# Query rows spread to all partitions by DMA, in a hybrid attention step

## What was changed

The query rows of all three kinds now stand in one small buffer, `qrows` (72 partitions; forgetting queries on 0 to 7, nsa on 32 to 39, memory on 64 to 71), the last two filled in the middle stage. Each row is spread by a DMA from one partition of it to 128 partitions, issued by SyncE between its page loads. The diagonals, the products with ones and with the identity, and the copies are gone, and so are the column copies of the queries. One PSUM bank that they used becomes a second one for the branch products, the buffers for gate values grow from two to three, and the waits follow.

```diff
 project, SyncE:
                 for at in range(0, EARLY * PAGES, 2 * KR):
+                    if at % PAGES == 0:
+                        b = at // PAGES
+                        sp.wait_ge(q_rows, 1)
+                        if b >= 2:
+                            sp.wait_ge(k_times, (b - 1) * PER)
+                        sp.dma_start(qrow[b % 2][:, :], k.query_row("fox", b)).then_inc(q_in[b % 2], 16)
...
 project, TensorE and ScalarE:
-                            nc.tensor.matmul(tsp[:, 256:512], k.ident[0:NB, b:b + 1].to_broadcast([NB, P]),
-                                             qrows[:, half * 256:half * 256 + 256], start=True, stop=True).then_inc(q_spread, 1)
...
-                            nc.scalar.activation(qrow[b % 2][:, half * 256:half * 256 + 256], tsp[:, 256:512], ACT.Copy).then_inc(q_out, 1)
...
 middle:
+                sc.wait_ge(rows_turned, 1)
+                for at in (32, 64):
+                    nc.scalar.activation(k.qrows[at:at + NB, :], ps[4][at:at + NB, :], ACT.Copy).then_inc(rows_placed, 1)
...
+                for at, place in ((32, K_Q), (64, K_MQ)):
+                    for c in range(4):
+                        last = nc.tensor.matmul(ps[4][at:at + NB, c * P:(c + 1) * P], k.fm[:, place + c, T:TT], k.ident, start=True, stop=True)
+                last.then_inc(rows_turned, 1)
...
+                te.wait_ge(rows_placed, 2)
                 te.wait_ge(gate_row, 2)
...
-                nc.vector.tensor_copy(k.qn[:, :, :], k.fm[:, K_Q:K_Q + 4, T:TT].rearrange("p c b -> p b c"))
...
 sample_and_merge:
+        ER = 3
+        e = [spare[:, 512 * i:512 * i + 512] for i in range(ER)]
...
-        row_bank, stat_bank, sum_bank, fv_bank = ps[0:2], ps[2], ps[3], ps[4]
-        gate_bank, z_bank = ps[5:7], ps[7]
+        stat_bank, sum_bank, fv_bank = ps[2], ps[3], ps[4]
+        gate_bank, z_bank = ps[5:7], [ps[7], ps[0]]
...
+                def load_row(kind, b):
+
+                    if kind == "fox":
+                        after(sp, k_times, (b - EARLY) * GROUPS)
+                        sp.dma_start(qrow[:, 0, :], k.query_row("fox", b)).then_inc(fox_row_in, 16)
+                    elif kind == "nsa":
+                        after(sp, small_scored, b * 4)
+                        sp.dma_start(qrows_of["nsa"], k.query_row("nsa", b)).then_inc(nsa_row_in, 16)
+                    else:
+                        after(sp, mem_product, b)
+                        sp.dma_start(qrows_of["mem"], k.query_row("mem", b)).then_inc(mem_row_in, 16)
+
+                load_row("fox", EARLY)
+                load_row("nsa", 0)
+                load_row("mem", 0)
...
-                    for which in "kvvkvkvkvvvvv":
+                    for which in "kvnmvkvkvkvvvvvf":
+                        if which in "nm" and b < LASTB:
+                            load_row("nsa" if which == "n" else "mem", b + 1)
+                        if which == "f" and b + 1 in fox_at:
+                            load_row("fox", fox_at[b + 1])
...
-                        te.wait_ge(e_free, product if n else 4)
+                        te.wait_ge(e_free, product - 1 if n else 4)
...
-                    nc.tensor.matmul(row_bank[e % 2][:, :], k.ones, qdiag.rearrange("p c n -> p (c n)"),
-                                     start=True, stop=True).then_inc(q_spread, 1)
...
-                        after(sc, e_free, product - 1)
+                        after(sc, e_free, product - ER + 1)
...
-                    nc.vector.tensor_tensor(qdiag, k.ident.unsqueeze(1).to_broadcast([P, 4, P]),
-                                            q[:, seq, :].unsqueeze(2).to_broadcast([P, 4, P]), ALU.mult).then_inc(qdiag_done, 1)
...
-                    nc.vector.tensor_copy(qrows_of[kind], row_bank[e % 2][:, :]).then_inc(q_in, 1)
...
 hybrid_step:
+        k.qd, k.sg, k.qrows = sb("qd", [P, NB, H]), sb("sg", [P, 12, NB]), sb("qrows", [72, BRW])
+
+        def query_row(kind, b):
+
+            at = {"fox": 0, "nsa": 32, "mem": 64}[kind] + b
+            return k.qrows[at:at + 1, :].unsqueeze(1).to_broadcast([1, P, BRW])
```

More of the change, by code:

```diff
@@ L506, in project @@
     groups_until = lambda n: min(EARLY * PER, round(EARLY * PER * sum(room[:n + 1]) / sum(room))) if n < N else EARLY * PER
[L507 to L510, removed]
     with ExitStack() as cx:
@@ L516, in project @@
         t1, t2 = sb("p_t1", [P, 2, TH]), sb("p_t2", [P, 2, TH])
-        qrows, qrow = sb("p_qrows", [NB, BRW]), [sb(f"p_qrow{i}", [P, BRW]) for i in range(2)]
+        qrow = [sb(f"p_qrow{i}", [P, BRW]) for i in range(2)]
         kpage = [k.oT[:, 8:10, :], k.oT[:, 10:12, :], k.mt[:, 4:6, :], k.mt[:, 6:8, :]]
         k_in = [sem(f"p_k_in{i}") for i in range(KG)]
-        k_times, k_free, q_turned, q_rows, q_spread, q_out = (
-            sem("p_" + n) for n in ("k_times", "k_free", "q_turned", "q_rows", "q_spread", "q_out"))
+        k_times, k_free, q_turned, q_rows = (sem("p_" + n) for n in ("k_times", "k_free", "q_turned", "q_rows"))
+        q_in = [sem(f"p_q_in{i}") for i in range(2)]
         w_in = [sem(f"p_w_in{i}") for i in range(RING)]
@@ L548, in project @@
             ch.uses_stg = ch.store is None or ch.rope
-        turns_before = lambda n: sum(ch.turn is not None for ch in chunks[:max(n - 2, 0)])
         def free_of(ch, engine):
@@ L580, in product @@
                     for i in range(1 if ch.mem else 2):
-                        if i == 1 or ch.mem:
-                            spread(ch.n, "middle")
                         for c in range(DC):
@@ L619, in turn @@
                         te.wait_ge(placed, 2 * (ch.turn_no - 1))
-                    after(te, q_out, sum(n <= ch.n + 2 for n, _ in spreads))
                     src = ch.final if ch.mem else ch.final
@@ L645, in _ @@
                         turn(chunks[n - 2])
-                    spread(n, "end")
             @block.scalar
@@ L686, in _ @@
                 for n in range(len(chunks) + 3):
-                    query(n, "middle")
                     if n < len(chunks):
@@ L710, in _ @@
                         sc.wait_ge(q_turned, 1)
-                        nc.scalar.activation(qrows[:, :], tsp[0:NB, :], ACT.Copy).then_inc(q_rows, 1)
+                        nc.scalar.activation(k.qrows[0:NB, :], tsp[0:NB, :], ACT.Copy).then_inc(q_rows, 1)
                     if n >= 2 and n - 2 < len(chunks) and chunks[n - 2].turn is not None:
@@ L715, in _ @@
                         copies(chunks[n - 2])
-                    query(n, "end")
             @block.gpsimd
@@ L742, in page_scores @@
                     if g == 0:
-                        ve.wait_ge(q_out, 2 * b + 2)
+                        ve.wait_ge(q_in[b % 2], 16 * (b // 2 + 1))
                     ve.wait_ge(k_in[n % KG], 16 * KR * (n // KG + 1))
@@ L813, in middle @@
         grow_done = sem("a_grow_done")
+        rows_turned, rows_placed = sem("q_rows_turned"), sem("q_rows_placed")
         s_done, x, exp_done, imp_done, imp_out, t, first_turned, spread_done, rows_done, p_turned, pt_out, o_done, o_out, top = (
@@ L1014, in _ @@
                     nc.vector.tensor_copy(k.qd[:, :, :].rearrange("p b (c q) -> p q b c", q=2)[:, q], turned_q[q]).then_inc(qd_done, 1)
-                nc.vector.tensor_copy(k.qn[:, :, :], k.fm[:, K_Q:K_Q + 4, T:TT].rearrange("p c b -> p b c"))
-                nc.vector.tensor_copy(k.qf[:, :, :], k.fm[:, K_FQ:K_FQ + 4, T:TT].rearrange("p c b -> p b c"))
-                nc.vector.tensor_copy(k.mq[:, :, :], k.fm[:, K_MQ:K_MQ + 4, T:TT].rearrange("p c b -> p b c"))
                 ve.wait_ge(vb, 1)
@@ L1566, in sample_and_merge @@
         heads_of = lambda b: NS if b in fox_of else NS - H
-        events = [("fox", 0)] + [(kind, b) for b in range(NB) for kind in ("nsa", "mem", "fox") if kind != "fox" or (b and b in fox_at)]
         parts_of = lambda b: (("win", 0), ("win", 1), ("slc", 0), ("slc", 1)) if b == 0 else (("slc", 0), ("slc", 1), ("win", 0), ("win", 1))
@@ L1570, in sample_and_merge @@
         scratch = kpage[:, KG * KR:2 * KG * KR, :].rearrange("p a n -> p (a n)")
-        event = {at: n for n, at in enumerate(events)}
         groups_of = lambda b: range(b * PER, (b + 1) * PER) if b < LATE // PER else range(0)
@@ L1585, in sample_and_merge @@
         spare = k.cst[:, AT["swap"]:AT["swap"] + 2048]
-        e = [spare[:, 512 * i:512 * i + 512] for i in range(2)]
-        tmp = spare[:, 1024:1536]
-        qdiag = spare[:, 1536:2048].rearrange("p (c n) -> p c n", c=4)
+        ER = 3
+        e = [spare[:, 512 * i:512 * i + 512] for i in range(ER)]
+        tmp = spare[:, 1536:2048]
         sf = k.cst[:, AT["swap"] + 2048:AT["swap"] + 2048 + FT * H].rearrange("p (n h) -> p n h", h=H)
@@ L1610, in sample_and_merge @@
         fox_new, fox_turned, fox_placed = sem("d_fox_new"), sem("d_fox_turned"), sem("d_fox_placed")
-        qdiag_done, q_spread, q_in, mem_product, mem_summed, sums_turned, placed = (
```

(65 more changed lines are left out.)

## What the kernel has to compute

```python
def _fox_sample(q, kv, logf, pool_kv, pool_logf, page_table, l):
    k_past = pool_kv[l, page_table, :, 0].reshape(DB, past, FOX_H, HD)
    s_p = jnp.einsum('bqhd,bshd->bhqs', q, k_past) * scale + a_new + r_past
...
    s_past = jnp.einsum('bqgrd,bqgkld->bqgrkl', qg, kv_sel[..., 0, :]) * scale   # nsa, selected blocks
    s_w = jnp.einsum('bqgrd,bsgd->bqgrs', qg, kv_w[:, :, 0]) * scale             # nsa, window
...
    s = jnp.einsum('bthd,bmhd->bhtm', q, mkv[:, :, 0]) * (MEM_HD ** -0.5)        # memory
...
    br = jnp.stack([o_nsa * silu(nsilu), o_fox * silu(fsilu), o_mem * silu(msilu)], axis=2)
    z = jnp.einsum('btkw,kwd->btkd', br, w_branch)
    merged = jnp.sum(sigmoid(bgate) * z, axis=2)      # then w_out, rmsnorm, residual
```

## The kernel as it stood

| | us |
|---|---|
| median of 3 runs (lowest, highest) | 1423.58 (1414.3, 1429.61) |
| the profiled execution, its span | 1424.95, 1423.2 |
| busy: TensorE, VectorE, ScalarE, GpSimd | 1204.9, 802.0, 228.5, 173.1 |
| a page of forgetting keys or values, 256 KB, issue to landing (median) | 3.6 to 4.4 |

### Profiler output for the unedited kernel

How to read it: one execution, slowest core, us unless ns; L and a number is a source line. 1 busy time by engine, 2 the same in 40 slices (tenths; PEclk the granted TensorE clock), 3 DMA queues, 4 the chain that set the end, 5 groups by cost and what they waited for, 6 DMA issues and landing times. The chain is left out here.

```text
span 1423.2 us, 27444 instructions
## 1 busy us (share of the span) xinstructions
PE 1204.9 (85%) x10100; PEld 813.7 (57%) x10100; DVE 802.0 (56%) x1167; ACT 228.5 (16%) x692; POOL 173.1 (12%) x149
## 2 busy tenths in 40 slices
PE   0656677999999577999999888989899799999996
PEld 0655566887888455544444466766556364665542
DVE  1444331298989973335544547676776948544123
ACT  0010041112121111233333410110000000000023
POOL 0000000120000000000000073144051422410000
PEclk9978879999999775699999999999999989998998
DMA  8898524267888632187767194466578767657620
GB/s 221 248 314 240 169 85 148 89 222 217 277 280 295 213 78 75 49 306 226 258 233 233 60 291 152 149 193 229 160 231 260 248 209 234 221 176 270 244 93 31
DMA packets 205900, 282.01 MB, mean 198 GB/s; under 512 B 21749, under 2 KB 126734, under 8 KB 205254
## 3 DMA queue, kind: packets, MB, share of 16 engines
q1 hardware_dynamic: 109958, 202.40, 43.0%
q10 hardware_dynamic: 89376, 60.01, 14.8%
q0 software_dynamic: 6432, 17.83, 3.8%
HBM read 273.26 MB, written 11.11 MB: 200 GB/s over the span
## 5 line engine op out<-in xcount | busy, mean ns | idle before, releaser
L1735 PE MATMUL bank<-xnT,e_wg 128*128 128x260 f32 x1152 | 282.9, 405 | 0.0
L1735 PEld LDWEIGHTS bank<-xnT,e_wg 128*128 128x128 f32 x1152 | 230.8, 203 | 54.5 <-issue 15.8
L585 PE MATMUL score_banks<-xnT,oT 128*128 128x260 f32 (+1 forms) x864 | 196.8, 386 | 8.4 <-DMA oT<-in_w_in 8.4
L1719 POOL DMA_INDIRECT d_slc<-in_cache_nsa_slc,selrow x128 | 154.8, 1210 | 273.5 <-PE score_banks L1811 234.1
L585 PEld LDWEIGHTS score_banks<-xnT,oT 128*128 128x128 f32 (+1 forms) x864 | 161.3, 189 | 38.4 <-DMA oT<-in_w_in 8.7
L249 PE MATMUL score_banks<-c_cols,c_w 64*64 64x64 f32 (+1 forms) x4096 | 97.2, 256 | 96.6 <-issue 58.3
L249 PEld LDWEIGHTS score_banks<-c_cols,c_w 64*64 64x64 f32 x4096 | 92.4, 168 | 101.2 <-issue 101.2
L299 DVE COPY c_cols<-oT 128x1024 f32<-128x1024 f32 x48 | 49.6, 1159 | 92.5 <-DMA oT<-in_cache_nsa_cmp 67.1
L1398 DVE TENSOR_REDUCE f_pt<-score_banks 128x2 f32<-128x512 f32 (+3 forms) x56 | 45.1, 805 | 80.0 <-PE score_banks L1319 78.0
L1743 PE MATMUL bank<-oT,e_wb 128*128 128x512 f32 x192 | 89.0, 607 | 0.0
L1363 PE MATMUL bank<-mt,rpast 128*8 128x512 f32 x320 | 59.9, 601 | 6.1 <-DMA mt<-in_cache_fox_kv 5.0
(11 more groups left out here) (390 smaller groups left out, 1447.1 us busy)
## 6 DMA issues: line engine op xcount, KB each, us to landing
mt<-in_cache_fox_kv SPq DMA_DIRECT2D x240, 256.0 KB, 3.8
d_kpage<-in_cache_fox_kv SPq DMA_DIRECT2D x96, 256.0 KB, 4.4
d_vpage<-in_cache_fox_kv SPq DMA_DIRECT2D x96, 256.0 KB, 3.6
oT<-in_cache_fox_kv SPq DMA_DIRECT2D x80, 256.0 KB, 3.8
e_wg<-in_w_in ACTq DMA_DIRECT2D x36, 512.0 KB, 5.1
oT<-in_cache_nsa_cmp SPq DMA_DIRECT2D x128, 128.0 KB, 3.8
oT<-in_w_in ACTq DMA_DIRECT2D x13, 1024.0 KB, 6.9
oT<-in_cache_nsa_cmp ACTq DMA_DIRECT2D x64, 128.0 KB, 3.7
```

What stands on the lines that cost most here:

```text
L585: last = nc.tensor.matmul(pj[ch.n % 2][i][0:ch.w, 0:NM if ch.mem else TH], w[:, c, ch.off:ch.off + ch.w], rhs, start=c == 0, stop=c == DC - 1)
L1719: nc.gpsimd.indirect_dma_start(out=slc[:, b % 2, n, :], out_offset=None, in_=k.cache_slc, in_offset=bass.IndirectOffsetOnAxis(ap=k.selrow[ ...
L1735: last = nc.tensor.matmul(gate_bank[n % 2][:, 0:TH], wg[product % WR][:, c, :], k.xnT[:, c, part * TH:(part + 1) * TH], start=c == 0, stop ...
```

## Forecast, written ahead of the run

It took the last stage, with TensorE busy nine tenths, as decisive: 20 to 25 us gained, 3 to 6 and about 2 us lost elsewhere. Weighing about 1402 us (cheap rows) against 1437 us (10 us rows) gave 1412 us, range 1390 to 1440.

## Timing with the edit

Run time went up by 6.9%.

The kernel became slower: 1523.63 us (median of 4 runs, 1519.09 to 1528.7) against 1426.59 us in the same session, a ratio of 1.0694 (95% interval 1.0615 to 1.0774). The profiled execution took 1523.44 us, its span 1521.4 us. Busy times after: TensorE 1192.4, VectorE 777.8, ScalarE 225.6, GpSimd 170.1 us. Every engine has less to do, and the span is 98.2 us longer.

The account below looks back on a forecast made before the run.

Parts of the forecast that it names:

- the price of a row: Row transfers in SyncE's queue: left open between a page's about 4 us (about 1402 us in all) and 10 us (1437 us).
- the 10 us: Row transfers: at 10 us each, pages queued behind come late in projection and last stage, undoing the gain.
- the strongest way to end slower: SyncE's queue: rows of 10 us hold up every page behind them, for 1437 us; slower by over 1% had chance 0.30.
- five rows at 4 us: Projection stage: if a row takes 10 us, five rows make the pages behind them late, at 4 us each.
- two steps with value pages at 5 us: Last stage: if a row takes 10 us, two of three value-bearing steps come late, at 5 us.
- 20 to 25 us: Last stage: gain from removing query-row products, diagonal waits and copies, only partly on the path in the first four sequences.
- the rows were to hide behind earlier work: All stages: at a page's price of about 4 us the 24 rows are hidden, for about 1402 us.
- the projection gains nothing: Projection stage: 20 spreading matmuls (some 8.5 us) leave TensorE, but VectorE, busy 37.22 of 40 us, ends the stage.
- 3 to 6 us for key pages no longer fetched ahead: Projection stage: first key pages stand behind a row in SyncE's queue, so some 3 to 6 us are lost.
- 2 us were counted: Middle stage: eight products and two copies are added, costing about 2 us.
- about 1402 us: Whole kernel: time if rows land at a page's price of about 4 us and hide behind earlier work.

## Looking back

### Why the prediction was wrong

The forecast was 1412 us, range 1390 to 1440; the kernel took 1523.6 us. A row below is a query's 512 numbers spread to 128 partitions by one DMA; a page is 256 KB of keys or values read from memory.

**Main cause.** A row spread by DMA from one SBUF partition to 128 takes 11.1 us when nothing else is under way, against 2.5 us for a page of the same 256 KB from memory. In the changed kernel the rows took 11.4 to 17.7 us (medians by buffer), and the key and value pages issued behind them came late: TensorE's wait for value pages rose from 8.3 to 72.8 us, VectorE's for key pages in the last stage from 2.8 to 49.0 us. With the row transfers reading 128 rows of memory instead, in the same places of the same queue and under the same waits, the kernel took 1411.6 us. The price of the rows is thus 112.0 us, all of the loss and more.

**The step that failed: the price of a row.** The prediction named it as the open term, a page's 4 us or 10 us, weighed the two and set its time near the first. The trace of before had no transfer with a single source partition, so no row could settle it, but the 10 us were the right case. The Trainium skill's page "SBUF — State Buffer", section "Door 1", gives 27.6 GB/s for four partitions of one port, from which the prediction estimated 9.5 us. The step from 64 to 256 KB of one partition measured 26.9 GB/s, so the trace agrees in size. That reading from one port is what limits a row is not shown: two rows from partitions 0 and 64, sent at once, took 11.1 and 18.8 us, not 11 us each.

**What 10 us would cost was mis-sized as well.** That dear rows hold up every page behind them in SyncE's queue stood in the prediction as the strongest way to end slower, and it is what happened; but it was priced at 1437 us. For the projection it took five rows at 4 us, 20 us; that stretch grew by 24.1 us, so this part held. For the last stage it took two steps with value pages at 5 us, 10 us. That stage lost 89.7 us against the run with rows at a page's price (585.7 against 496.0 us).

The trace shows where. Behind the three rows at the start of the stage VectorE waited 22.6 us for key pages. Then all seven steps that send two rows back to back paid, the second row landing 16.8 us or more after its issue: behind the first three pairs VectorE waited 6.0 to 10.1 us for key pages, behind the last four TensorE waited 13.1 to 17.5 us for value pages. One of these waits, 17.54 us, is 3.28 us when rows cost a page's price. SyncE itself was held too, which the prediction did not consider: behind each pair one reading of page numbers took 2.9 to 7.5 us and one issue of a page 5.7 to 7.7 us, where 0.3 us is usual. With 16 rows of the last stage moved to ScalarE's queue and to a later place, each still dear, the kernel took 1467.6 us and the wait for value pages was 16.8 us: what a slow transfer costs depends on what is issued behind it.

**What held: a gain is there, smaller than forecast.** The prediction gave 20 to 25 us to the last stage for the products, diagonals and copies that left TensorE and VectorE. With rows at a page's price that stage was 14.7 us shorter (510.7 to 496.0 us, one trace each), the transfers' own cost and the second bank included. At that price the rows were to hide behind earlier work; they did not quite, for TensorE's wait for value pages was still 17.6 us, after 8.3. The prediction also said that the projection gains nothing from the ten products that left TensorE there (20 entries of the trace, which it counted as products), since VectorE ends that stage: 271.0 us at a page's price against 269.7 us. Its 3 to 6 us for key pages no longer fetched ahead did not appear: VectorE's first page product starts 47.3 us after the first projection product at a page's price, 47.4 us before. The middle stage cost 6 us (53.6 to 59.8 us) where 2 us were counted.

For this case the prediction wrote about 1402 us, but its own terms, 20 to 25 us gained and 3 to 6 and 2 us lost, add up to 1404 to 1412 us from 1423.6. Its 1437 us is about the middle of that sum and the 30 us for dear rows. The 1411.6 us measured at a page's price lie at the upper end of that sum, in part by luck, since its terms missed in both directions. The kernel with its real rows did not have that price.

**What stays open.** How much of the last stage's loss comes through SyncE's own queue and how much through engines shared with other queues was not separated, nor why SyncE's readings and issues behind a row take so long. The effect of the second bank for branch results was not measured alone. A kernel that spreads its real queries from a row of memory, at the 3.2 us that such a transfer took by itself, was not run.

### What to carry to other kernels

Before replacing a matmul and a copy by a DMA, time that DMA by itself with its real source: 256 KB from one partition took 11.1 us, from 128 partitions 2.3 us, and one row of memory read 128 times 3.2 us. Then look at what stands behind it in every queue, since a transfer that arrives in time can still make its followers late: the rows themselves were waited for 3.9 us in the last stage, the pages behind them 72.8 us by TensorE and 49.0 us by VectorE. The pages' median time from issue to landing does not show this (4.2 and 4.7 us after, 3.6 and 4.4 us before). When an engine's work moves to the DMA queues, count the queues' time as part of the sum, and not the engines' alone.

### What was not expected of the hardware

A page on another queue is held by a row that has begun: issued 2.75 us into it, the page took 9.0 us, and 2.7 us when issued together with the row. Rows from two far-apart partitions gain little from two queues: 18.8 us for both, against 20.7 us from one partition. SyncE's reading of page numbers, 0.3 us before in every one of 48 cases of the last stage, took up to 7.5 us behind rows.

TensorE's busy time from the first gate product to the first output product did not fall although most of the products that spread the queries (23.8 us in all) had left it: 464.24 us before and 464.34 us after. The granted clock, a mean over the stretch of its two levels of 1.2 and 2.4 GHz, was 0.94 of full speed before and 0.87 after, where TensorE had stood idle for longer; with rows at a page's price the busy time was 453.98 us at 0.92. That the clock accounts for the difference is not shown by a run of its own. The two windows, us, busy by engine, granted clock, DMA share and GB/s, before and then after:

```profile
829.00:1339.00 510.00, 464.24 (x2237) 310.83 (x2235) 327.86 (x409) 37.83 (x130) 149.45 (x124) 0.94 0.67 215
```

```profile
852.00:1437.00 585.00, 464.34 (x2207) 310.20 (x2207) 307.95 (x376) 39.09 (x131) 143.27 (x120) 0.87 0.76 198
```

The DMA engines were busy for 0.76 of the longer stretch, after 0.67, while they moved fewer bytes a second: 198 against 215 GB/s.
